# Rotations, transposes and gate functions of a four-layer hybrid network, moved between the streamed weight units

### Which function is being tuned?

```python
p = h @ w_in                                   # first kind of layer
(cq, ckv, k_rope, mq, mk, mv, rq, rk, rv, rg, g_mla, g_moba, g_ret) = jnp.split(p, IN_SPLIT_IDX, axis=-1)
o_mla  = mla_branch(cq, ckv, k_rope, ...)      # 8 heads, rotation of 32 of 96 columns
o_moba = moba_branch(mq, mk, mv, ...)          # 8 heads, rotation of 16 of 64 columns
o_ret  = retention_branch(rq, rk, rv, rg, ...) # 4 heads, rotation of all 64 columns; ends in silu(g) * o
merged = (sigmoid(g_mla) * (o_mla @ w_branch_mla) + sigmoid(g_moba) * (o_moba @ w_branch_moba)
          + sigmoid(g_ret) * (o_ret @ w_branch_ret))
...
branch_a = (o_gla * silu(gg)) @ w_o_gla        # second kind of layer
q = apply_axial_rope(rms_norm_2(aq.reshape(b, s, ATTN_HEADS, HEAD_DIM), g_q_norm), cos, sin)
branch_b = gqa_attention(q, k, v) @ w_o_attn
mixed = sigmoid(gate_a) * branch_a + sigmoid(gate_b) * branch_b
```

### What was edited?

In the first kind of layer the rotation of the block attention's q and k leaves unit 13 for the loop over latent heads. The retention's transposes go ahead of the last context of that loop, and three of the block attention's four ahead of the last retention context. One unit is put between the transposes and the first scores of both softmax loops, and taken from each loop's first entry. The silu gate of the retention is read out plain and made by one Silu over all rows at unit 50; the last step of the retention's output goes to unit 52. In the second kind of layer the rotations of the q heads are spread over the units of the linear attention's loop, and the four gate chunks are read out plain, with two Sigmoids over 128x2048 near the end of the attention loop.

```diff
-MLA_UNITS = [2, 2, 2, 1, 2, 2, 1, 2, 1, 0]
+MLA_UNITS = [1, 2, 2, 1, 2, 2, 1, 2, 1, 0]
-MOBA_UNITS = [2, 1, 1, 1, 2, 1, 1, 1, 1, 0]
+MOBA_UNITS = [1, 1, 1, 1, 2, 1, 1, 1, 1, 0]
# TensorE
             if h >= 2:
+                if h == heads + 1 and ahead_of_last:
+                    ahead_of_last()
                 emptied((tag, "t", h - 2))
                 context(tag, h - 2, v, MLA_V, blocks, 4)
...
+        s.on(1)
         for j in range(4):
             emptied(("mla", "q", j)); emptied(("mla", "k", j))
+        def turn_ret():
+            pe.wait_ge(*n.next("rows_ready"))
+            for w, col in (("q", RQ), ("k", RK)):
+                turn(("ret", w, 0), lambda t, k: L.proj[:, t, col + k * P:col + (k + 1) * P], (0, 1), among=(0, 1, 2))
+
         softmax_heads("mla", MLA_H, lambda h: L.qT[0:QK_D, h, :], lambda h: L.kT[0:QK_D, h, :],
-                      lambda t, h: L.vm[:, t, h, :], MLA_UNITS)
+                      lambda t, h: L.vm[:, t, h, :], MLA_UNITS, turn_ret)
 
         pe.wait_ge(*n.next("rows_ready"))
-        for w, col in (("q", RQ), ("k", RK)):
-            turn(("ret", w, 0), lambda t, k: L.proj[:, t, col + k * P:col + (k + 1) * P], (0, 1))
         turn_half("mla", 0, y_tile)
...
             s.on(RET_UNITS[h])
+            if h == RET_H:
+                for w, col, j in (("q", MQ, 0), ("q", MQ, 1), ("k", MK, 0)):
+                    turn(("moba", w, j), lambda t, k: L.proj[:, t, col + k * P:col + (k + 1) * P], (2 * j, 2 * j + 1), among=(0, 1, 2))
             if h:
                 emptied(("ret", "s", h - 1))
                 context("ret", h - 1, ...)
-        for w, col in (("q", MQ), ("k", MK)):
-            for j in range(2):
-                turn(("moba", w, j), lambda t, k: L.proj[:, t, col + k * P:col + (k + 1) * P], (2 * j, 2 * j + 1))
+        turn(("moba", "k", 1), lambda t, k: L.proj[:, t, MK + k * P:MK + (k + 1) * P], (2, 3), among=(0, 1, 2))
+        s.on(1)
# ScalarE
-        if c.name == "gate":
+        if c.name == "gate" or c.name == "silu" and ln < LAYERS:
...
-                                            ACT.Identity if ln < LAYERS and c.to < G_MOBA else ACT.Sigmoid if ln >= LAYERS or c.to < G_RET else ACT.Identity,
+                                            ACT.Sigmoid if c.name == "gate" and ln < LAYERS and G_MOBA <= c.to < G_RET else ACT.Identity,
...
+    def silu_of_retention():
+
+        c = next(c for c in L.plan.chunks if c.ln == ln and c.name == "silu")
+        act.wait_ge(*n.at(f"pair{c.pair}_drained", c.turn + 1))
+        nc.scalar.activation(L.proj[:, :, RG:RG + COLS], L.proj[:, :, RG:RG + COLS], ACT.Silu).then_inc(*n.up("silu_ready"))
...
         split_half("moba", 0)
+        silu_of_retention()
         sigmoids(G_MLA, G_RET)
...
             if h == 8:
                 split_half("attn", 0)
+                sigmoids(at2(G_A), at2(G_B))
# VectorE
-        s.to(13)
-        rope_heads(proj[:, :, MQ:MV].rearrange("p t (h d) -> p t h d", d=MOBA_D), 2 * MOBA_H, MOBA_R // 2, "moba")
...
         def beside_mla(h):
-            if h == 3:
+            if h == 1:
+                rope_heads(proj[:, :, MQ:MV].rearrange("p t (h d) -> p t h d", d=MOBA_D), 2 * MOBA_H, MOBA_R // 2, "moba")
+            elif h == 3:
                 rope_heads(proj[:, :, RQ:RV].rearrange("p t (h d) -> p t h d", d=RET_K), 2 * RET_H, RET_K // 2, "ret")
+                tell("rows_ready")
+            elif h == MLA_H + 1:
+                empty(("ret", "k", 0), L.kT[:, 0:2, :], 2 * TOK)
...
-        softmax_heads("moba", MOBA_H, MOBA_D ** -0.5, 0, MOBA_UNITS, lambda h: retention_out(h) if h < 5 else None)
+        softmax_heads("moba", MOBA_H, MOBA_D ** -0.5, 0, MOBA_UNITS, lambda h: retention_out(h) if h < 4 else None)
...
+        s.to(52)
+        retention_out(4)
...
-            if h == 1:
-                head_squares(0, 4)
-            elif h == 2:
-                for t in range(NT):
-                    head_rope(0, 4, t)
-            elif h == 3:
-                head_squares(4, 8)
-                for t in range(NT):
-                    head_rope(4, 8, t)
-            s.on(3)
+            if h in (1, 3):
+                head_squares(2 * h - 2, 2 * h + 2)
+            s.on(1)
+            if h >= 2:
+                head_rope(4 * h - 8, 4 * h - 4, 0)
+            s.on(1)
+            if h >= 2:
+                head_rope(4 * h - 8, 4 * h - 4, 1)
+            s.on(1)
```

More of the change, by code:

```diff
@@ L181 @@
     'raw3_loaded'         : [150, 0, 0],
-    'bank0_filled'        : [103, 0, 0],
+    'bank0_filled'        : [106, 0, 0],
     'bank1_filled'        : [106, 0, 0],
-    'bank2_filled'        : [106, 0, 0],
-    'bank3_filled'        : [86, 0, 0],
-    'bank0_drained'       : [103, 0, 0],
+    'bank2_filled'        : [105, 0, 0],
+    'bank3_filled'        : [84, 0, 0],
+    'bank0_drained'       : [106, 0, 0],
     'bank1_drained'       : [106, 0, 0],
-    'bank2_drained'       : [106, 0, 0],
-    'bank3_drained'       : [86, 0, 0],
+    'bank2_drained'       : [105, 0, 0],
+    'bank3_drained'       : [84, 0, 0],
     'pair0_drained'       : [73, 0, 0],
@@ L194 @@
     'scaled_rows'         : [4, 0, 0],
-    'rows_ready'          : [66, 0, 0],
+    'rows_ready'          : [68, 0, 0],
     'ple_rows'            : [8, 0, 0],
@@ L203 @@
     'table_loaded'        : [6, 0, 0],
-    'gates_ready'         : [2, 0, 0],
-    'glu_ready'           : [18, 0, 0],
+    'silu_ready'          : [2, 0, 0],
+    'gates_ready'         : [4, 0, 0],
+    'glu_ready'           : [16, 0, 0],
     'dve_step'            : [410, 0, 0],
@@ L585, in context, with softmax_heads @@
             last.then_inc(*n.up(f"bank{b}_filled"))
-    def softmax_heads(tag, heads, q, k, v, units):
+    def softmax_heads(tag, heads, q, k, v, units, ahead_of_last=None):
         blocks = {(1, 0): 0, (1, 1): P, (0, 0): TOK}
@@ L656, in first_layer @@
         s.to(50)
-        pe.wait_ge(*n.next("rows_ready", 2))
+        pe.wait_ge(*n.next("rows_ready"))
         turn_half("moba", 0, y_tile)
         s.to(55)
+        pe.wait_ge(*n.next("rows_ready"))
         turn_half("ret", 0, lambda t, k: L.y[:, t, COLS + k * P:COLS + (k + 1) * P])
@@ L1431, in read_out @@
     def read_out(c):
-        if c.name in ("gate", "plain", "ple"):
+        if c.name in ("gate", "plain", "ple") or c.name == "silu" and ln < LAYERS:
             return
@@ L1446, in read_out @@
         elif c.name.startswith("branch"):
-            if c.name == "branch_mla" and c.to == 0:
+            if c.name in ("branch_mla", "branch_gla") and c.to == 0:
                 dve.wait_ge(*n.next("gates_ready"))
@@ L1450, in read_out @@
                  "branch_gla": at2(G_A), "branch_attn": at2(G_B)}[c.name] + c.to
-            if c.name not in ("branch_mla", "branch_ret"):
+            if c.name == "branch_moba":
                 gate = L.plan.chunk(ln, "gate", g)
@@ L1526, in retention_out @@
         elif step == 4:
+            dve.wait_ge(*n.next("silu_ready"))
             link(v.tensor_tensor(o, o, proj[:, :, RG:RG + COLS], ALU.mult))
@@ L1577, in beside_mla @@
         def beside_mla(h):
-            if h == 3:
+            if h == 1:
+                rope_heads(proj[:, :, MQ:MV].rearrange("p t (h d) -> p t h d", d=MOBA_D), 2 * MOBA_H, MOBA_R // 2, "moba")
+            elif h == 3:
                 rope_heads(proj[:, :, RQ:RV].rearrange("p t (h d) -> p t h d", d=RET_K), 2 * RET_H, RET_K // 2, "ret")
+                tell("rows_ready")
+            elif h == MLA_H + 1:
+                empty(("ret", "k", 0), L.kT[:, 0:2, :], 2 * TOK)
+        s.on(1)
         softmax_heads("mla", MLA_H, QK_D ** -0.5, 0, MLA_UNITS, beside_mla)
-        empty(("ret", "k", 0), L.kT[:, 0:2, :], 2 * TOK)
         split_half("mla", 0)
@@ L1590, in first_layer @@
             s.on(RET_UNITS[h])
+            if h == RET_H:
+                empty(("moba", "k", 0), L.kT[:, 0:2, :], 2 * TOK)
             if h in (2, 4):
@@ L1595, in first_layer @@
                 drain(v.tensor_copy(y[:, :, COLS + g * 256:COLS + (g + 1) * 256], mix[:, b, :].rearrange("p (t c) -> p t c", t=NT)), key)
-        for j in range(2):
-            empty(("moba", "k", j), L.kT[:, 2 * j:2 * j + 2, :], 2 * TOK)
+        empty(("moba", "k", 1), L.kT[:, 2:4, :], 2 * TOK)
+        s.on(1)
         dve.wait_ge(*n.dma("params_loaded", 2 * (ln + 1)))
-        softmax_heads("moba", MOBA_H, MOBA_D ** -0.5, 0, MOBA_UNITS, lambda h: retention_out(h) if h < 5 else None)
+        softmax_heads("moba", MOBA_H, MOBA_D ** -0.5, 0, MOBA_UNITS, lambda h: retention_out(h) if h < 4 else None)
         if ln == LAYERS - 1:
```

### Where does the old version spend its time?

How to read it: one execution, slowest core, us unless ns; L and a number is a source line. 1 busy time by engine, 2 the same in 40 slices (tenths; PEclk the granted TensorE clock), 3 DMA queues, 4 the chain that set the end, 5 groups by cost and what they waited for, 6 DMA issues and landing times.

```text
span 2010.1 us, 24905 instructions
## 1 busy us (share of the span) xinstructions
PE 1916.9 (95%) x9121; PEld 1563.6 (78%) x9121; DVE 1242.8 (62%) x2041; ACT 998.0 (50%) x1510; POOL 127.9 (6%) x52
## 2 busy tenths in 40 slices
PE   7999999999999999999999999999799999999996
PEld 6777888888777888877777787888677778878885
DVE  6756673547756674557569566575566684666645
ACT  4445554444445554444634745454546356464544
POOL 0000018200000008300000000000000000000000
PEclk9999999999999999999999999999989999999998
DMA  6444555556444555555534344656444343455562
GB/s 221 136 136 116 177 179 178 181 184 187 132 122 124 178 179 177 186 172 144 188 121 126 126 155 154 194 157 209 142 120 146 111 146 126 157 157 183 174 199 73
DMA packets 167499, 315.32 MB, mean 157 GB/s; under 512 B 12282, under 2 KB 20172, under 8 KB 167252
## 3 DMA queue, kind: packets, MB, share of 16 engines
q1 hardware_dynamic: 166784, 312.01, 50.1%
q10 hardware_dynamic: 596, 1.73, 0.2%
HBM read 312.65 MB, written 1.05 MB: 156 GB/s over the span
## 4 chain that ended last, share of the span: by engine, by line
PE 88%; DVE 6%; ACT 4%; issue 2%; DMA 0%; ACTq 0%; DVEq 0%
PE acc L542 76%; PE mix L514 4%; PE mix L582 2%; DVE lo L1279 1%; PE mix L786 1%; ACT hi L960 1%; PE mix L757 1%; ACT junk L1004 1%; PE mix L551 1%; DVE x L1362 1%; PE mix L776 1%; PE mix L570 0%; PE mix L744 0%; DVE kT L1297 0%; PE mix L716 0%
## 5 line engine op out<-in xcount | busy, mean ns | idle before, releaser
L960 ACT ACTIVATE hi<-raw 128x1024 fp32r<-128x1024 f32 x600 | 634.5, 1061 | 636.5 <-PE acc L542 591.7
L1279 DVE TENSOR_TENSOR lo<-raw,hi 128x1024 fp32r<-128x1024 f32 x552 | 666.2, 1226 | 242.6 <-ACT hi L960 227.2
L542 PE MATMUL acc<-hi,xTh 128*128 128x512 f32 (+3 forms) x1760 | 699.9, 398 | 15.1 <-DVE lo L1279 6.3
L542 PE MATMUL acc<-lo,xTh 128*128 128x512 f32 (+3 forms) x1760 | 684.0, 389 | 0.0
L542 PE MATMUL acc<-hi,xTl 128*128 128x512 f32 (+3 forms) x1760 | 684.0, 389 | 0.0
L542 PEld LDWEIGHTS acc<-hi,xTh 128*128 128x128 f32 x1760 | 338.4, 192 | 92.5 <-issue 25.5
L542 PEld LDWEIGHTS acc<-hi,xTl 128*128 128x128 f32 x1760 | 337.7, 192 | 67.7
L542 PEld LDWEIGHTS acc<-lo,xTh 128*128 128x128 f32 x1760 | 338.8, 192 | 61.3
L542 PE MATMUL acc<-hi,hTh 128*128 128x512 f32 x432 | 171.8, 398 | 0.3 <-DVE lo L1279 0.3
L933 POOL TENSOR_TENSOR lo<-raw,hi 128x1024 fp32r<-128x1024 f32 x48 | 127.7, 2687 | 693.7 <-ACT hi L960 693.7
L542 PE MATMUL acc<-hi,hTl 128*128 128x512 f32 x432 | 171.2, 396 | 0.0
(11 more groups left out here) (212 smaller groups left out, 1620.9 us busy)
## 6 DMA issues: line engine op xcount, KB each, us to landing
raw<-in_w_in SPq DMA_DIRECT2D x200, 512.0 KB, 3.8
raw<-in_w_ffn_in SPq DMA_DIRECT2D x80, 512.0 KB, 4.3
raw<-in_w_mlp_up SPq DMA_DIRECT2D x64, 512.0 KB, 3.9
raw<-in_w_mlp_down SPq DMA_DIRECT2D x64, 512.0 KB, 4.6
raw<-in_w_ffn_out SPq DMA_DIRECT2D x44, 512.0 KB, 4.3
raw<-in_w_out SPq DMA_DIRECT2D x32, 512.0 KB, 4.2
raw<-in_w_o_gla SPq DMA_DIRECT2D x16, 512.0 KB, 3.8
raw<-in_w_o_attn SPq DMA_DIRECT2D x16, 512.0 KB, 3.7
```

The source lines that it names most:

```text
L542: last = nc.tensor.matmul(out, a[:, t * P:(t + 1) * P], w[:, slot, part, 0:c.n], start=(k == 0 and a is ah and w is L.hi), stop=(k == c.k_ ...
L960: nc.scalar.activation(L.hi[:, slot], L.raw[:, slot], ACT.Copy).then_inc(*n.up("hi_ready"))
L1279: v.tensor_tensor(L.lo[:, slot], L.raw[:, slot], L.hi[:, slot].bitcast(F32), ALU.subtract).then_inc(*n.up("low_by_dve"))
```

### How fast was the old version?

| | |
|---|---|
| median of 3 runs | 2012.54 us (2009.66 to 2013.27) |
| the profiled execution: time, span | 2011.93 us, 2010.1 us |
| TensorE (PE) busy | 1916.9 us, 95% of the span |
| VectorE (DVE) busy | 1242.8 us, 62% |
| ScalarE (ACT) busy | 998.0 us, 50% |
| mean granted TensorE clock | 0.977 |
| PE before transposes, until a residual row of `x` | 20.5 us, 5 times |
| PE before contexts, until the transposed probabilities (`probT`, `attnT`) | 9.2 us, 14 times; 7.1 us, 6 times |
| PE before scores, until `kT` | 6.6 us, 4 times |
| PE before streamed products, until `lo` / until a read-out of the pair | 6.5 us, 8 times / 5.3 us, 4 times |

### What did the forecast say?

TensorE, busy in 95% of the span, was taken as the bound. Waits removed, 13.8 us in the two first-kind layers and 8.2 in the two second-kind, made 22 us, less 2 given back: 1992.5 us, range 1986 to 2003.

### What happened to the run time?

The kernel needs nearly the same time, 0.44% less.

The changed kernel took 2003.07 us (median of 6 runs, 2002.31 to 2004.67) against 2012.33 us of the kernel before (6 runs, 2009.66 to 2013.27): a ratio of 0.9956, with a 95% interval of 0.9943 to 0.9969. It is faster by 9.3 us, that is by 0.4%; 20 us were forecast, and the time lies just above the forecast range.

A forecast was written before the change was run, and what follows sets the result against it.

The forecast's parts named there:

- because high parts are made three units ahead where the large Sigmoids stand, these were to cost TensorE nothing, and the Silu at unit 50 nothing either: Large Sigmoids, 1.91 us each, stand where high parts are three units ahead; they and the Silu cost TensorE nothing.
- The prediction's own counter-case: ScalarE work in a row delays high parts and transposed probabilities some 7 us in four layers: about 2019 us; slower 0.03.
- Spreading the rotations over the linear attention's units: Second kind of layer: spreading the rotations removes the 2.00 us wait for a low part.
- The rotation ahead of the latent projection's read-out: First kind of layer: without VectorE's rotation before the read-out, 2.2 us of the latent projection's 2.37 us wait goes.
- The unit between transposes and scores, and the transposes in other banks: First kind of layer: the unit fills waits of 1.83 us (kT) and 1.45 us (block attention); other banks remove 0.79 us.
- The 1.08 us wait before the latent transposes: First kind of layer, before the retention: stays, since transposes of the latent rows still need the last output rows.
- 0.6 us beside it: First kind of layer: the moved turns cover something like 0.6 us of the wait for probT.
- Without the table changes between exponentials and sigmoids: Second kind of layer: dropping these table changes removes about 2.1 of the 2.15 us wait for attnT.
- The 2 us for the order of banks: Given back for three banks instead of four and a shifted order, which may open waits of about 0.5 us per opening.

### Why was the prediction wrong?

The direction was right, and the waits named as the price of the old order were the right ones. It was wrong in size: 22 us of waits were to go, 2 us to be given back, and 9.3 us were gained. The main cause is that ScalarE's new work, counted as free, held up the weight stream and cost 8.3 us of waits: with that work broken up, and nothing else changed, the kernel took 1990.95 us and not 2003.07 us (the rest of that difference is matmul time, by the granted clock). Most of the other terms were also counted too high.

- **The step that failed: because high parts are made three units ahead where the large Sigmoids stand, these were to cost TensorE nothing, and the Silu at unit 50 nothing either.** A unit is 12 matmuls of 0.227 us (two row blocks of the weight, two tiles of tokens, three products), 2.7 us in all, and not 24 as the description of the kernel before has it; three units ahead are 8.2 us of work, where by that count they would be 16 us. ScalarE's piece of two table loads, Silu and two Sigmoids keeps high parts back for 7.3 us, behind 1.2 us of another read-out, where it had been 4.9 us, and the next high and low part take 2.4 us more before TensorE can go on. TensorE then waited 2.46 us for a low part in both layers of the first kind, and 2.37 in place of 0.69 us for attnT in both layers of the second: 8.3 us given back. With the Sigmoids of the first kind moved three units away from the Silu, the kernel took 1995.13 us; with the Sigmoids of the second kind parted as well, 1990.95 us; the 2.46 us waits were gone, and the 2.37 us waits back at 0.69 us. The ScalarE part without any of the moves brought the same 2.46 us waits; its 2015.70 us against 2011.86 us is not a settled difference, its waits are. The prediction's own counter-case (ScalarE's work in a row holds up high parts and probabilities by some 7 us in each of four layers) had named this mechanism, with too large a price: 2.46 us a layer of the first kind and 1.68 us a layer of the second were measured.
- **Spreading the rotations over the linear attention's units was to remove a 2.00 us wait, 4 us in two layers.** Mis-sized: 1.02 us of it stays, four units later, and 0.22 and 0.23 us are new around it in the third layer (0.20 us in the fourth), so 0.5 to 0.8 us a layer was gained. Between two low parts VectorE still makes twelve short steps around the root and then the scaling of the heads, 3.4 us from 1078.56 us on in the third layer, and the low part that TensorE waits for stands behind them. Only the rotations had been spread.
- **The rotation ahead of the latent projection's read-out was to give 2.2 us a layer.** The wait fell from 2.37 to 0.39 us. But a wait of 0.34 us (0.22 us in the second layer) for the next read-out of y gave way to one of 1.16 us for the read-out of vm behind it, where TensorE now arrives earlier. Net 1.0 to 1.2 us.
- **The unit between transposes and scores, and the transposes in other banks, were to give 1.83 + 1.45 + 0.79 us a layer.** All three waits went in full. But a wait of 1.23 us for the first head's probabilities in the block attention's loop is new. The unit taken from the front of that loop is the likely reason; no run put that unit back alone, but the wait is there with the moves and without the ScalarE part too. Net 2.8 of 4.1 us.
- **The 1.08 us wait before the latent transposes was to stay, and 0.6 us beside it to be covered.** Both held: 1.22 us stayed, and of 1.12 + 0.58 us for probT 0.58 us is left, a gain of 1.1 us. Half of it comes from the ScalarE part, which takes a table load out at the silu read-out: with the moves alone the 1.12 us wait stayed.
- **Without the table changes between exponentials and sigmoids, 2.1 of 2.15 us for attnT were to go.** 1.4 us went: 0.73 us was left, with the moves and without them. The Trainium skill, page "ScalarE: Activation LUTs", section "Table sets: the hidden batching unit", advises to group ScalarE's calls by table set. The grouping was had: ScalarE made 32 table loads of 1.28 us in place of 44. It bought little, because the grouped work stood in one piece in front of work that TensorE needed; with the moves alone and all loads in place the kernel took 2002.00 us, and 2003.07 us with the grouping added.
- **The 2 us for the order of banks** were not needed as such: the wait of 2.03 us ahead of the second layer's retention scores is 1.97 us after the change, and the first layer has none, before or after.

Summed over a layer of the first kind: 1.2 + 2.8 + 1.1 - 0.1 - 2.5 = 2.5 us, where 6.9 us were forecast; over one of the second kind 0.5 + 1.4 - 1.7, about nothing, and 0.8 us more in the fourth layer, where a wait for attn went; 4.1 us were forecast. That is some 6 us in four layers, and the whole idle time fell by 7.4 us.

That the kernel with both pairs of Sigmoids moved or parted took 1990.95 us, close to the forecast of 1992.5 us, is partly luck. Of the 20.6 us between its profiled execution and that of the kernel before, 14.5 us are idle time; the other 6.1 us are matmul time, for which the prediction had no term.

### What carries over to other kernels?

Before work is put into a stream, work out how long the lookahead lasts in microseconds from the consumer's own rows, and compare it with the longest single piece that the producer then does, with what already stands in front of that piece and the next part behind it included. Moving long activations into one batch saves table loads but makes a longer piece: part it, and leave the producer a few units between the parts (three here). And a wait taken away lets the consumer arrive earlier at the next hand-over, so look there before its whole length is counted.

### What did the runs show of the hardware?

- The clock made part of the difference between kernels whose matmuls are the same. After a wait of 2.37 us at 54.18 us in the kernel before, the granted clock was 0.71 over the 4 us that follow; in the changed kernel, with 0.39 us of wait at that place, it was 1.00. After the changed kernel's wait of 2.46 us in the first layer it was 0.59 over 4 us, after the same wait in the second layer 1.00, and with the ScalarE part alone 1.00 after both. So a wait of this length may cost more than itself, but does not always. Where the clock fell, matmuls of 128x512 started 0.43 us apart in place of 0.23 us for about 3.3 us, some 1.6 us lost. The Trainium skill, page "TensorE: Matmul & The Clock Gate", section "What's actually happening", says that the gate passes either the half or the full clock, by how busy TensorE has been recently; the values between are then a mix of 1.2 and 2.4 GHz within the stretch.
- A table load cost ScalarE 1.28 us and hardly more: the Silu at 198.96 us starts 1.30 us after its load does at 197.66 us, and the load starts 0.02 us after the read-out ahead of it. The Trainium skill, page "ScalarE: Activation LUTs", section "What ACT_TABLE_LOAD costs", gives 1283 ns for the load, which agrees, and 1380 ns of drain beside it, which does not appear here: by this trace a switch of tables costs 1.28 us. Silu and Sigmoid did not share a table: a load stands between them.
- One and the same kernel, the ScalarE part without the moves, took 2011.53 to 2012.80 us in four runs (mean granted clock 0.979 to 0.981) and 2015.66 to 2016.74 us in six (0.977 to 0.978). So a difference of 4 us between medians was not settled there; the single waits in the trace were.
